# One encoder layer on 8 cores: the front laid out anew (x first, then the K, Q and P weights in shared slots)

## The chip, the cores and the metric

The kernel runs on 8 cores of one Trainium2 chip. Each core has TensorE (PE, the matmuls), VectorE (DVE), ScalarE (ACT), GpSimd (POOL) and SyncE (SP, which here issues nearly all transfers), an on-chip store SBUF, eight PSUM banks of 512 float32 words per partition, and 16 DMA engines that bring data from HBM. The metric is the time of one execution in microseconds, which is that of the slowest core. Cores 0 to 3 lie on one die and cores 4 to 7 on the other.

## The reference

One layer, 1024 tokens of 1024 channels, float32. What is computed:

```python
h = rms_norm(x, norm1_g)
proj = h @ w_in                       # (1024, 1024) @ (1024, 1280): u 512, q 512, k 128, v 128
a = pool_mixer(u)                     # trailing means over 2, 4, 8, 16 tokens, minus u; 128x128 map per group
b = swa_sink_attention(q, k, v)       # 8 query heads, 2 key heads, chunks of 64, window 128, ALiBi, QK norm, sinks
x = x + concat(a, b) @ w_out          # (1024, 1024) @ (1024, 1024)
hid = square(relu(rms_norm(x, norm2_g) @ w_up))     # 1024 -> 4096
x = x + hid @ w_down                  # 4096 -> 1024
```

A query sees its own chunk of 64 tokens and the one before it; a pooled token sees at most 15 tokens before it.

## The kernel before, in words

Each core takes 128 tokens of its own and the 64 before them (192 "keys") and computes the whole layer for them. No core talks to another; each reads all the weights, 45.46 MB in all.

**Pieces.** The weights come as 52 pieces in the order of the table `PIECES`: K (keys and values, 4 pieces of 256 KB), Q (4 of 512 KB), P (the pooled branch, 4 of 512 KB), O (output projection, 4 of 1 MB), U and D (MLP up and down, 1 MB each), then smaller D and L pieces at the end. K0 to K3, Q0 and so on name the first kinds; O1 to O4 are the output pieces in order of use (attention rows and pool rows of the left half of the columns, then of the right half), and U1 to U4 the first four up pieces. SP brings a piece into the ring `raw` of 9 slots; piece i waits until piece i - 9 has been used (the counter `w_used`, which TensorE steps once a piece).

**Splitting.** A float32 product is made of three single-pass products: ScalarE rounds a piece to a short float, its high part (`high_part`, L331), VectorE subtracts it from the piece to get the low part (`low_part`, L497), and TensorE adds high x high, low x high and high x low (`passes`, L691 to L693). A piece in the set `WHOLE` is not split: TensorE multiplies the float32 values themselves (L713, L752, L847), which it runs as two records per product. Before the change K0, K1, Q0, Q1, Q2 and O1 are whole. The activations are split in the same way: `x_gain` (x times the norm's gain, L504) into `x_hi` (L336) and `x_lo` (L509).

**Order of work.** Nothing is scheduled by a program: each engine has a list written out by hand, with waits on counters between the engines. TensorE's list is K0, K1, Q0, Q1, Q2, the sum of squares of x (`sum_squares`, L928), Q3, K2, K3, then P0 to P3, each followed by its share of the 64 tokens before the core's own (`x_halo`, L736 and L737), with the transposes of the normed queries and keys after P1's own part and the attention scores (L784) before P2. Then come the transposes of the probabilities (L820), the pooling (L804, L805), the attention (`attend`, L828), the pool map (`mix`, L813), O1 (L847) to O4, transposes of the new x (`transpose_x1`, L857; the second four lie in the middle of U1, ahead of its third part), and the MLP, from U1 on. The sum of squares is made from `x_sq`, which ScalarE and GpSimd square and GpSimd adds up in three steps (L291).

**VectorE's list** around the head: the softmax's maxima and small terms (`softmax_head`, from L566), its denominators and scaling (`softmax_tail`, to L585), low parts, `b_low` and `a_low`, and `add_x1` (L610), which adds the projection to x and lets `transpose_x1` go. **ScalarE's list**: exponentials (L400), copies out of PSUM, the high parts, `copy_b` (L412), `b_high` (L416), `a_high` (L394), `x1T_high` (L423). Both lists are strictly in order: what stands behind a waiting instruction waits too.

## Time and profile before

| what | value |
|---|---|
| time, 3 runs | 153.86 to 155.49 us, median 155.41 us |
| profiled execution, slowest core (core 1) | span 162.0 us |
| its cores 0 to 3 | spans 160.7 to 162.0 us, clock 0.881 to 0.903 |
| its cores 4 to 7 | spans 154.2 to 157.7 us, clock 0.924 to 0.952 |
| TensorE busy, core 4 | 145.7 us of 154.3 (94%) |
| VectorE, ScalarE, GpSimd busy, core 4 | 114.3, 105.0, 23.8 us |
| moved by DMA | 45.46 MB, 295 GB/s over core 4's span |

The spans are from the first to the last instruction; the profile gives no other time for that execution. The timed runs lie at 153.9 to 155.5 us, like the spans of cores 4 and 5 (154.3 and 154.2 us); the first die ran at a lower clock when it was profiled. Core 4 is therefore read for durations, and core 7, the slowest of its die, beside it. In a timeline a matmul's length overlaps the next one's, so the pace is read from start to start.

### The profile page before, as it was taken

The page shows a single profiled execution, that of the slowest core. Times are in us where ns is not written, and L with a number is a line of the kernel's source. Part 1 is how long each engine was busy: PE and PEld are TensorE (multiplying, and loading weights), DVE is VectorE, ACT ScalarE, POOL GpSimd, SP SyncE. Part 2 cuts the span into 40 slices and gives each one's busy share as a digit, 9 for nine tenths or more (in the row PEclk, how much of TensorE's full clock was granted, in tenths as well). Part 3 has the DMA queues.
Part 4 walks back from the last instruction along what each step waited for, and adds up shares of the span by engine and source line. Part 5 has one row for each costly group of instructions (what it writes and reads, how often), then busy time and mean ns, then how long its engine had stood idle before and what let it go on. Part 6 is the DMA issues. An engine that isn't in the chain of part 4 may idle for free.

```text
span 162.0 us, 2172 instructions; the slowest of 8 cores (154.2 to 162.0 us)
## 1 busy us (share of the span) xinstructions
PE 151.8 (94%) x658; PEld 120.7 (75%) x658; DVE 114.1 (70%) x109; ACT 104.7 (65%) x124; POOL 23.8 (15%) x32
## 2 busy tenths in 40 slices
PE   5787399999999999999999999999999999999993
PEld 2352189787858888888888888888888888888882
DVE  0315994868889779958598677847948939843972
ACT  0045745879798749598759568496595596473900
POOL 4123726981000005500000000000000000000000
PEclk9999978999998889888888888888988889989999
DMA  4899999999999999999999999999999756544003
GB/s 126 183 316 324 344 291 272 340 361 331 353 332 342 338 336 326 346 344 360 338 328 346 344 338 334 352 340 330 334 330 334 265 168 200 190 134 129 0 0 129
DMA packets 9370, 45.46 MB, mean 281 GB/s; under 512 B 1296, under 2 KB 2320, under 8 KB 5264
## 3 DMA queue, kind: packets, MB, share of 16 engines
q1 hardware_dynamic: 9216, 45.32, 84.6%
q8 instruction: 5, 0.08, 0.2%
q14 instruction: 5, 0.04, 0.1%
q10 hardware_dynamic: 144, 0.02, 0.1%
HBM read 44.81 MB, written 0.52 MB: 280 GB/s over the span
## 4 chain that ended last, share of the span: by engine, by line
PE 85%; DMA 7%; SPq 4%; DVE 1%; issue 1%; ACT 0%; DVEq 0%; ACTq 0%
PE bank L691 24%; PE bank L693 24%; PE bank L692 24%; DMA raw<-w 7%; PE bank L884 2%; SPq L239 2%; PE bank L847 2%; SPq L246 1%; PE bank L737 1%; PE bank L736 1%; PE bank L784 1%; DVE low L497 1%; PE bank L804 1%; PE bank L813 1%; PE bank L857 1%
## 5 line engine op out<-in xcount | busy, mean ns | idle before, releaser
L497 DVE TENSOR_TENSOR low<-raw,high 128x2048 fp32r<-128x2048 f32 (+2 forms) x46 | 86.9, 1927 | 21.5 <-ACT high L331 21.5
L331 ACT ACTIVATE high<-raw 128x2048 fp32r<-128x2048 f32 (+2 forms) x46 | 72.3, 1612 | 1.9 <-DMA raw<-w 1.9
L691 PE MATMUL bank<-high,x1T_hi 128*128 128x512 f32 x64 | 27.7, 433 | 0.0
L691 PE MATMUL bank<-high,hT_hi 128*128 128x512 f32 (+1 forms) x68 | 27.6, 406 | 0.0
L693 PE MATMUL bank<-high,hT_lo 128*128 128x512 f32 (+1 forms) x68 | 27.5, 404 | 0.0
L692 PE MATMUL bank<-low,hT_hi 128*128 128x512 f32 (+1 forms) x68 | 27.5, 404 | 0.0
L692 PE MATMUL bank<-low,x1T_hi 128*128 128x512 f32 x64 | 27.0, 421 | 0.0
L693 PE MATMUL bank<-high,x1T_lo 128*128 128x512 f32 x64 | 26.9, 421 | 0.0
L691 PEld LDWEIGHTS bank<-high,hT_hi 128*128 128x128 f32 x68 | 14.1, 208 | 2.6
L692 PEld LDWEIGHTS bank<-low,hT_hi 128*128 128x128 f32 x68 | 14.1, 208 | 2.6
L693 PEld LDWEIGHTS bank<-high,hT_lo 128*128 128x128 f32 x68 | 14.1, 207 | 2.6
L693 PEld LDWEIGHTS bank<-high,x1T_lo 128*128 128x128 f32 x64 | 13.4, 210 | 2.8
L692 PEld LDWEIGHTS bank<-low,x1T_hi 128*128 128x128 f32 x64 | 13.4, 210 | 2.4
L691 PEld LDWEIGHTS bank<-high,x1T_hi 128*128 128x128 f32 x64 | 13.4, 209 | 2.4
L433 ACT ACTIVATE relu<-bank,rinv 128x512 f32<-128x512 f32 x8 | 5.5, 691 | 12.5 <-PE bank L693 11.0
L443 ACT ACTIVATE hT_hi<-bank 128x512 fp32r<-128x512 f32 x8 | 4.8, 598 | 11.9 <-PE bank L884 11.9
L504 DVE TENSOR_TENSOR x_gain<-xT_s,cols_s 128x384 f32<-128x384 f32 x4 | 2.2, 558 | 7.8 <-DMA xT_s<-xT 7.8
L691 PE MATMUL bank<-high,x_hi 128*128 128x512 f32 (+1 forms) x18 | 7.0, 390 | 0.4 <-DVE low L497 0.4
L624 DVE TENSOR_TENSOR hT_lo<-bank,hT_hi 128x512 fp32r<-128x512 f32 x8 | 5.5, 684 | 2.3 <-ACT hT_hi L443 2.3
L693 PE MATMUL bank<-high,x_lo 128*128 128x512 f32 (+1 forms) x18 | 6.9, 385 | 0.0
L692 PE MATMUL bank<-low,x_hi 128*128 128x512 f32 (+1 forms) x18 | 6.8, 380 | 0.0
L752 PE MATMUL bank<-raw,x_gain 128*128 128x512 f32 x12 | 5.8, 604 | 0.9 <-DMA raw<-w 0.9
(113 smaller groups left out, 168.1 us busy)
## 6 DMA issues: line engine op xcount, KB each, us to landing
raw<-w SPq DMA_DIRECT2D x32, 1024.0 KB, 12.1
raw<-w SPq DMA_DIRECT2D x16, 512.0 KB, 7.2
raw<-w SPq DMA_DIRECT2D x4, 256.0 KB, 8.2
xT_s<-xT SPq DMA_DIRECT2D x4, 192.0 KB, 6.3
x_tok<-x SPq DMA_DIRECT2D x1, 512.0 KB, 16.3
pool_map_s<-pool_map SPq DMA_DIRECT2D x1, 256.0 KB, 15.0
y<-x SPq DMA_DIRECT2D x1, 256.0 KB, 2.5
y<-x SPq DMA_DIRECT2D x2, 128.0 KB, 1.8
```

The lines of the kernel that those rows point to most:

```text
L239: sp.dma_start(raw_of(i), src).then_inc(w_in[i % RAW], 16)
L331: nc.scalar.activation(hi_of(i), raw_of(i), ACT.Copy).then_inc(w_hi, 1)
L433: nc.scalar.activation(relu[fb % 2], bank[Z_B[fb % 3]], ACT.Relu, scale=rinv2).then_inc(relu_ready, 1)
L443: nc.scalar.activation(hT_hi[fb % 3], bank[HT_B[fb % 3]].rearrange("p (f n) -> p f n", f=4), ACT.Copy).then_inc(hT_hi_ready, 1)
L497: nc.vector.tensor_tensor(out=lo_of(i), in0=raw_of(i), in1=hi_of(i).bitcast(F32), op=ALU.subtract).then_inc(w_lo, 1)
L624: nc.vector.tensor_tensor(out=hT_lo[fb % 3], in0=bank[HT_B[fb % 3]].rearrange("p (f n) -> p f n", f=4), in1=hT_hi[fb % 3].bitcast(F32), op ...
L691: nc.tensor.matmul(out, a_hi, b_hi, start=first, stop=False)
L692: nc.tensor.matmul(out, a_hi, b_lo, start=False, stop=False)
L693: return nc.tensor.matmul(out, a_lo, b_hi, start=False, stop=last)
L752: last = nc.tensor.matmul(bank[Q_B], x_gain[:, k, own], raw_of(i)[:, half_cols(n)], start=k == 0, stop=k == KT - 1)
L847: last = nc.tensor.matmul(bank[X1_B[dh]], b_T[:, n, :], raw_of(i)[:, n * BANK:(n + 1) * BANK], start=first, stop=final)
L884: last = nc.tensor.transpose(bank[HT_B[fb % 3]][:, f * P:(f + 1) * P], hid[fb % 2][:, f * P:(f + 1) * P], ident)
```

## The change

- `PIECES` has K0 to K3 first, then Q0 to Q3, then P0 to P3; x comes ahead of K2. The twelve front pieces lie in slots 0 to 4 of both rings, several to a slot, each with a semaphore of its own; an output or up piece waits for the last piece of its slot.
- Whole are now K0, K1 and K2 alone. Q0 to Q3 and O1 take three passes. O1 and O2 are split in two halves each (`half_high`, `half_low`).
- x is squared and split in quarters: ScalarE squares all four, GpSimd adds three times 384 elements and once 192. GpSimd builds the pooling bands first, and `rate` is loaded at the start by ScalarE's queue. ScalarE loads its table of functions early (`primer`).
- The rows of `x_halo` are zero but for the 16 nearest tokens; its matmuls keep their size. They are moved behind all of P's own part: P0's share ahead of the scores, the rest behind them.
- The score and attention matmuls of the two key heads alternate; `copy_pooled` moves from VectorE to ScalarE; `band_halo` and `pool_map` come in one transfer.
- The third output piece (O3) is split after `a_high` and `a_low` and no longer before `copy_b`.

```diff
-KEY_VALUE = [("K", j, 0, BANK) for j in range(4)]
-PIECES = KEY_VALUE[0:2] + [("Q", j, 0, 2 * BANK) for j in range(4)] + KEY_VALUE[2:4]
+PIECES = [("K", j, 0, BANK) for j in range(4)]
+PIECES += [("Q", j, 0, 2 * BANK) for j in range(4)]
 PIECES += [("P", j, 0, 2 * BANK) for j in range(4)]
+FRONT = len(PIECES)
...
-WHOLE = {AT["Q", j, 0] for j in range(3)} | {AT["K", j, 0] for j in range(2)} | {AT["O", 1, 0]}
+WHOLE = {AT["K", j, 0] for j in range(3)}
+HALVED = {AT["O", 1, 0], AT["O", 0, 0]}
+FRONT_SLOT = [(0, j * BANK) for j in range(4)] + [(1 + j // 2, j % 2 * 2 * BANK) for j in range(8)]
+LAST_OF_SLOT = {s: max(i for i in range(FRONT) if FRONT_SLOT[i][0] == s) for s in range(5)}
 def split_count(i):
-    return sum(1 for j in range(i + 1) if j not in WHOLE)
+    return sum(1 for j in range(i + 1) if j not in WHOLE | HALVED)
+def slot_of(i, slots):
+    if i < FRONT:
+        return FRONT_SLOT[i]
+    return (5 + i - FRONT) % slots, 0
+def held_before(i, slots):
+    n = 5 + i - FRONT
+    if n - slots < 0:
+        return None
+    return LAST_OF_SLOT[n - slots] if n - slots < 5 else i - slots
...
-                if i >= RAW:
-                    sp.wait_ge(w_used, i - RAW + 1)
                 src = w_d[OFFSETS[i]:OFFSETS[i + 1]].rearrange("(p n) -> p n", p=P)
-                sp.dma_start(raw_of(i), src).then_inc(w_in[i % RAW], 16)
-            with_quarter = {AT["K", 0, 0]: 0, AT["K", 1, 0]: 1, AT["Q", 1, 0]: 2, AT["Q", 2, 0]: 3}
-            for i in range(AT["P", 3, 0] + 1):
-                if i in with_quarter:
-                    j = with_quarter[i]
-                    sp.dma_start(xT[:, 2 * j:2 * j + 2, :], xT_d[j]).then_inc(xT_in[j], 16)
+                if i < FRONT:
+                    sp.dma_start(raw_of(i), src).then_inc(front_in[i], 16)
+                    return
+                if held_before(i, RAW) is not None:
+                    sp.wait_ge(w_used, held_before(i, RAW) + 1)
+                sp.dma_start(raw_of(i), src).then_inc(w_in[slot_of(i, RAW)[0]], 16)
+            def load_quarter(j):
+                sp.dma_start(xT[:, 2 * j:2 * j + 2, :], xT_d[j]).then_inc(xT_in[j], 16)
+            load_quarter(0)
+            load_piece(AT["K", 0, 0])
+            load_quarter(1)
+            load_piece(AT["K", 1, 0])
+            load_quarter(2)
+            load_quarter(3)
+            for i in range(AT["K", 2, 0], AT["Q", 3, 0] + 1):
                 load_piece(i)
             sp.dma_start(dist, dist_d).then_inc(dist_in, 16)
-            sp.dma_start(rate, rate_d.to_broadcast([P, TOK])).then_inc(rate_in, 16)
-            load_piece(AT["O", 0, 0])
-            load_piece(AT["O", 1, 0])
-            sp.dma_start(band_halo, band_halo_d).then_inc(band_halo_in, 16)
-            sp.dma_start(pool_map, pool_map_d).then_inc(pool_map_in, 16)
-            for i in range(AT["O", 0, 0] + 1, FIRST_MLP):
+            for i in range(AT["P", 0, 0], AT["O", 1, 0] + 1):
+                load_piece(i)
+            sp.dma_start(tables, tables_d).then_inc(tables_in, 16)
+            for i in range(AT["O", 1, 0] + 1, FIRST_MLP):
                 load_piece(i)
             sp.dma_start(x_tok, x_d).then_inc(x_tok_in, 16)
...
+            for j in range(1, KT // 2):
+                pool.wait_ge(x_sq_ready, j + 1)
+                if j > 1:
+                    pool.wait_ge(x_sq_sum, j - 1)
+                nc.gpsimd.tensor_tensor(out=x_sq[:, 0:2, :], in0=x_sq[:, 0:2, :], in1=x_sq[:, 2 * j:2 * j + 2, :],
+                                        op=ALU.add).then_inc(x_sq_sum, 1)
+            pool.wait_ge(x_sq_sum, 3)
+            nc.gpsimd.tensor_tensor(out=x_sq[:, 0, :], in0=x_sq[:, 0, :], in1=x_sq[:, 1, :],
+                                    op=ALU.add).then_inc(x_sq_sum, 1)
             pool.wait_ge(band_steps, 2 * GROUPS + 1)
             for g in range(GROUPS):
                 nc.gpsimd.tensor_tensor(out=band[:, g, :], in0=band[:, g, :], in1=ident,
                                         op=ALU.subtract).then_inc(band_steps, 1)
+            inverse_root(var1, rinv1, 3, var1_ready, rinv1_ready)
+            inverse_root(k_var, k_r, 4, k_var_ready, k_r_ready)
+            inverse_root(q_var, q_r, 8, q_var_ready, q_r_ready)
...
-            x_high(0)
-            square_x()
-            x_high(1)
+            sc.dma_start(rate, rate_d.to_broadcast([P, TOK])).then_inc(rate_in, 16)
+            sc.wait_ge(warm, 1)
+            nc.scalar.activation(primer, load[:, 0:1], ACT.Exp).then_inc(primed, 1)
+            for j in range(KT // 2):
+                x_high(j)
+                square_x(j)
+            high_part(3)
             halo_high()
+            high_part(4)
             high_part(5)
+            square_k()
             high_part(6)
             high_part(7)
+            scale_distances(0)
             high_part(8)
+            copy_values()
+            high_part(9)
             square_q()
-            high_part(9)
             high_part(10)
-            square_k()
+            copy_kT()
             high_part(11)
-            scale_distances()
-            copy_values()
+            scale_distances(1)
+            half_high(12, 0)
             copy_qT()
-            copy_kT()
-            high_part(13)
+            half_high(12, 1)
+            copy_u_own()
+            half_high(13, 0)
             exponentials(0)
             exponentials(1)
-            copy_u()
+            copy_u_halo()
+            half_high(13, 1)
             copy_pT(0)
             copy_pT(1)
-            high_part(14)
+            copy_pooled()
             copy_b()
             b_high()
             a_high()
+            high_part(14)
...
-            for j in range(KT // 2):
-                gain_x(j)
+            gain_x(0)
+            gain_x(1)
             x_low(0)
+            gain_x(2)
             x_low(1)
+            gain_x(3)
+            x_low(2)
+            x_low(3)
+            low_part(3)
             halo_low()
+            low_part(4)
             low_part(5)
+            input_variance()
+            key_sums()
             low_part(6)
+            key_norm()
             low_part(7)
-            input_variance()
             low_part(8)
+            low_part(9)
             query_sums()
-            low_part(9)
-            key_sums()
-            query_norm()
-            key_norm()
             low_part(10)
             low_part(11)
+            query_norm()
+            half_low(12, 0)
+            half_low(12, 1)
             softmax_head(0)
             softmax_head(1)
+            half_low(13, 0)
             softmax_tail(0)
             softmax_tail(1)
-            low_part(13)
-            copy_pooled()
-            low_part(14)
+            half_low(13, 1)
             b_low()
             a_low()
+            low_part(14)
             low_part(15)
+            add_x1(0)
             low_part(16)
-            add_x1(0)
+            x1T_low(0)
             low_part(17)
-            x1T_low(0)
             add_x1(1)
             low_part(18)
...
             def score():
                 pe.wait_ge(qT_ready, 1)
                 pe.wait_ge(kT_ready, 1)
-                for s in range(2):
-                    half = slice(s * HD, (s + 1) * HD)
-                    for c in range(2):
-                        for b in range(2):
+                for c in range(2):
+                    for b in range(2):
+                        for s in range(2):
+                            half = slice(s * HD, (s + 1) * HD)
                             a = (2 * c + b) * P
                             last = nc.tensor.matmul(bank[SC_B[s]][:, a:a + P], q_T[half, c, 2 * b:2 * b + 2, :],
                                                     k_T[half, c, :], start=False, stop=c == 1 and b == 1)
-                    last.then_inc(scores_done, 1)
+                            if c == 1 and b == 1:
+                                last.then_inc(scores_done, 1)
...
-            project_kv(0)
-            project_kv(1)
-            for j in range(3):
+            for j in range(4):
+                project_kv(j)
+            project_q(0)
+            sum_squares()
+            for j in range(1, 4):
                 project_q(j)
-            sum_squares()
-            project_q(3)
-            project_kv(2)
-            project_kv(3)
             project_u(0)
-            project_u(1, transpose_qk)
+            transpose_k()
+            project_u(1)
+            project_u(2)
+            project_u(3)
+            transpose_q()
+            project_u_halo(0)
             score_bias()
             score()
-            project_u(2)
-            project_u(3)
+            for j in range(1, 4):
+                project_u_halo(j)
+            pool_own()
             transpose_probs(0)
             transpose_probs(1)
-            pool_tokens()
-            attend(0)
-            attend(1)
+            pool_halo()
+            attend()
             mix()
```

VectorE from the last softmax scaling to the second half of x1, before. `low4` is here the low part of O2, `low5` O3, `low6` O4, `low7` U1, `low8` U2, `low0` U3; `x1` from `bank2` is the left half and from `bank3` the right half:

```order
L585 TENSOR_TENSOR scores1_93<-scores1_93,inv_den1_144 128x256 x2
L497 TENSOR_TENSOR low4_56<-raw4_47,high1_62 128x2048
L591 COPY pooled_T_103<-bank0 128x256 x2
L497 TENSOR_TENSOR low5_57<-raw5_48,high2_63 128x2048
L604 TENSOR_TENSOR abT_lo_89<-b_T_90,abT_hi_88 128x512
L597 SCALAR_TENSOR_TENSOR abT_lo_89<-bank1,cols_s_115,abT_hi_88 128x128 x4
L497 TENSOR_TENSOR low6_58<-raw6_49,high3_64 128x2048
L497 TENSOR_TENSOR low7_59<-raw7_50,high4_65 128x2048
L610 TENSOR_TENSOR x1_87<-bank2,x_tok_86 128x512
L497 TENSOR_TENSOR low8_60<-raw8_51,high5_66 128x2048
L618 SCALAR_TENSOR_TENSOR x1T_lo_75<-bank4,cols_s_115,x1T_hi_74 128x128 x4
L610 TENSOR_TENSOR x1_87<-bank3,x_tok_86 128x512
```

The same stretch of the changed kernel, where `low6` is O2's, `low7` O3's, `low8` O4's, `low0` U1's and `low1` U2's:

```order
L655 TENSOR_TENSOR scores1_93<-scores1_93,inv_den1_144 128x256 x2
L565 TENSOR_TENSOR low6_58<-raw6_49,high0_61 128x1024
L668 TENSOR_TENSOR abT_lo_89<-b_T_90,abT_hi_88 128x512
L661 SCALAR_TENSOR_TENSOR abT_lo_89<-bank1,cols_s_114,abT_hi_88 128x128 x4
L559 TENSOR_TENSOR low7_59<-raw7_50,high1_62 128x2048
L559 TENSOR_TENSOR low8_60<-raw8_51,high2_63 128x2048
L674 TENSOR_TENSOR x1_87<-bank2,x_tok_86 128x512
L559 TENSOR_TENSOR low0_52<-raw0_43,high3_64 128x2048
L682 SCALAR_TENSOR_TENSOR x1T_lo_75<-bank4,cols_s_114,x1T_hi_74 128x128 x4
L559 TENSOR_TENSOR low1_53<-raw1_44,high4_65 128x2048
L674 TENSOR_TENSOR x1_87<-bank3,x_tok_86 128x512
```

O3's low part has moved behind `abT_lo`, and U2's low part now stands between `x1T_lo` of the left half and the right half of x1. On ScalarE the stretch after the exponentials reads, in the changed kernel (`high0` is O2's second half, `high1` O3's, `high2` O4's, `high3` U1's, `high4` U2's):

```order
L433 ACTIVATE u_halo_102<-bank3,rinv1_120 128x512
L373 ACTIVATE high0_61<-raw6_49 128x1024
L457 ACTIVATE probs_T0_94<-bank4 128x512
L457 ACTIVATE probs_T1_95<-bank7 128x512
L437 ACTIVATE pooled_T_103<-bank0 128x512
L462 ACTIVATE b_T_90<-bank5 128x512
L466 ACTIVATE abT_hi_88<-b_T_90 128x512
L444 ACTIVATE abT_hi_88<-bank1,cols_s_114 128x128 x4
L366 ACTIVATE high1_62<-raw7_50 128x2048
L366 ACTIVATE high2_63<-raw8_51 128x2048
```

Before, O3's high part (`high2_63<-raw5_48`) stood ahead of `b_T`, and four whole high parts (O4, U1, U2, U3) lay between `abT_hi` and the first `x1T_hi`; now five do (O3, O4, U1, U2, U3).

## Rows read from the trace of the kernel before

**Rows 1.** All cores of the profiled execution: span, mean granted clock.

```profile
core 1: 162.0 us, clock 0.893
core 4: 154.3 us, clock 0.952
core 7: 157.7 us, clock 0.924
```

**Rows 2.** Core 4 by stretches; the first row names the columns.

```profile
core 4: us, PE busy (x) PEld busy (x) DVE busy (x) ACT busy (x) POOL busy (x), PEclk, DMA share, GB/s
21.10:24.40 3.30, 3.30 (x13) 2.92 (x13) 2.50 (x7) 1.61 (x3) 0.87 (x1) 0.50 0.92 230
21.20:29.70 8.50, 8.50 (x44) 7.59 (x43) 5.62 (x14) 5.47 (x10) 4.94 (x5) 0.81 0.90 231
56.60:151.60 95.00, 95.00 (x433) 79.01 (x431) 76.29 (x50) 70.07 (x63) 4.72 (x2) 0.95 0.88 300
```

**Rows 3.** Timeline of core 4, TensorE: start us, length us, operation, idle before.

```profile
19.16 0.79 PE L928 MATMUL bank<-ones,x_sq 128*128 128x1 f32 x8 [2.67 <-POOL x_sq L291]
...
31.97 1.71 PE L784 MATMUL bank<-k_T,q_T 64*128 64x128 f32 x16
...
41.59 1.09 PE L828 MATMUL bank<-probs_T,values 128*64 128x256 f32 x8
...
43.61 3.63 PE L847 MATMUL bank<-raw,b_T 128*128 128x512 f32 x8
...
47.30 0.39 PE L692 MATMUL bank<-low,abT_hi 128*128 128x512 f32 x1
47.53 0.40 PE L693 MATMUL bank<-high,abT_lo 128*128 128x512 f32 x1
```

**Rows 4.** Timeline of core 4, VectorE.

```profile
21.85 1.22 DVE L497 TENSOR_TENSOR low<-raw,high 128x1024 fp32r<-128x1024 f32 x1
...
33.23 0.69 DVE L566 TENSOR_REDUCE s_max<-bank 128x4 f32<-128x512 f32 x1 [1.03 <-PE bank L784]
...
38.13 0.76 DVE L585 TENSOR_TENSOR scores<-scores,inv_den 128x256 f32<-128x256 f32 x2
...
47.07 4.49 DVE L497 TENSOR_TENSOR low<-raw,high 128x2048 fp32r<-128x2048 f32 x2 [0.66 <-ACT high L331]
51.48 0.69 DVE L610 TENSOR_TENSOR x<-bank,x_tok 128x512 f32<-128x512 f32 x1
...
55.36 1.13 DVE L618 SCALAR_TENSOR_TENSOR x1T_lo<-bank,cols_s,x1T_hi 128x128 fp32r<-128x128 f32 x4 [0.99 <-ACT x1T_hi L423]
```

**Rows 5.** Timeline of core 4, GpSimd and below it ScalarE.

```profile
14.22 4.79 POOL L291 TENSOR_TENSOR x_sq<-x_sq 128x768 f32<-128x768 f32 x3 [5.87 <-ACT x_sq L341]
...
29.09 3.49 POOL L303 TENSOR_SCALAR band<-rate_s 128x128 f32<-128x128 f32 x4
...
19.41 1.06 ACT L331 ACTIVATE high<-raw 128x1024 fp32r<-128x1024 f32 x1 [1.00 <-DMA raw<-w]
...
42.83 0.60 ACT L412 ACTIVATE b_T<-bank 128x512 f32<-128x512 f32 x1 [0.78 <-PE bank L828]
...
44.05 1.12 ACT L394 ACTIVATE abT_hi<-bank,cols_s 128x128 fp32r<-128x128 f32 x4
45.05 3.73 ACT L331 ACTIVATE high<-raw 128x2048 fp32r<-128x2048 f32 x2
...
52.31 1.92 ACT L331 ACTIVATE high<-raw 128x2048 fp32r<-128x2048 f32 x1 [0.79 <-DMA raw<-w]
54.14 1.12 ACT L423 ACTIVATE x1T_hi<-bank,cols_s 128x128 fp32r<-128x128 f32 x4
```

**Rows 6.** Timeline, TensorE, second transposes of x1: core 4, then core 7.

```profile
58.10 0.70 PE L857 MATMUL bank<-ident,x 128*128 128x128 f32 x4
...
59.63 0.70 PE L857 MATMUL bank<-ident,x 128*128 128x128 f32 x4
```

**Rows 7.** Page of core 4, part 2: GB/s in 40 slices of the span.

```profile
GB/s 102 192 328 322 338 326 134 311 344 343 341 353 346 333 342 353 327 355 340 344 331 363 321 363 308 272 321 338 359 329 344 353 336 324 357 308 152 0 0 136
```

189 lines of the change are left out of this document (98 added, 91 removed).

## The prediction

> **What bounds the kernel now.** I read the list of cores first, then the time in stretches, then the timelines of one core around the front, engine by engine. The slowest core of the profiled execution needed 162.0 us, but cores 4 to 7 lie at the level of the timed runs [rows 1]; I sum against core 4, 154.3 us, which is 1.1 us under the median of 155.41, and look at core 7, 157.7 us, beside it. The reader is to see in [rows 2] that from the first up piece on TensorE is busy for all of 95.0 us of 95.0, at a mean clock of 0.95. So the MLP has one length, which this change doesn't touch, and starting it x us earlier ends the kernel x us earlier, as long as ScalarE, VectorE and the transfers keep ahead. The point to follow is the second group of x1's transposes, in the middle of U1: it starts at 58.10 on core 4 and at 59.63 on core 7 [rows 6]. All of the working goes to where this point lands.
>
> In front of it, TensorE had one long wait: 2.67 us for GpSimd's sums, ahead of the sum of squares [rows 3]. Behind that wait its clock was granted at 0.50 for 3.3 us [rows 2], the 1.2 GHz level, which costs some 1.65 us.
>
> **Part 1, TensorE's own work.** A three-pass matmul of 512 columns starts 0.23 us after the one before it (47.30 to 47.53, [rows 3]), so 1.38 us for a 512 KB piece and 2.76 for a 1 MB piece. The whole O1 takes from 43.61 until its last record, 3.63 us with that record's overhang, so about 3.46 of pace or 0.43 a record. Thus O1 in three passes saves 0.7 us; three whole Q pieces (4 records of 0.43, 1.73) become 1.38, saving 1.05; K2 goes the other way, 1.38 to 1.73, costing 0.35. The halo matmuls keep their size: zeros cost what tokens cost. Alternating heads: the eight score matmuls last 1.71 us [rows 3], and 16 records of 128 columns at 0.43 for 512 are 1.72, so nothing overlaps in the old order, and the rows can't show the new one; the bounds are 0 and half, 0.85, and I take 0.8, since consecutive matmuls now use other rows of the array. The Trainium skill, in "TensorE: Matmul & The Clock Gate", part 3 on packing, says that matmuls on different row groups run together, almost at the length of one; by it the gain would be the full half, by the row alone nothing. TensorE alone would gain 0.7 + 1.05 - 0.35 + 0.8 = 2.2 us, the wait of 2.67 and perhaps the slow clock's 1.65. That is 6.5 us, if it never had to wait elsewhere. It will.
>
> **Part 2, to the scores.** The x quarters and K come at the same place or earlier; K0 and K1 cost what they did. P0 has the same bytes ahead of it as before but for 128 KB of distances, so it lands near 19.4 again, where its high part started [rows 5], and Q3 one and a half microseconds sooner or more. GpSimd adds 1344 elements in 4.79 us now [rows 5]. Its new list adds the same three times 384 and once 192: 4.8 to 5.9 us, behind the bands. With x complete two transfers sooner I take the sums as done at 15.4, and the sum of squares right behind Q0, ending at 17.1 on TensorE instead of 19.95 (19.16 + 0.79, [rows 3]). From there VectorE carries the chain. Between it and the scores stand six low parts of 1.22 us [rows 4], 7.3 us, and the small steps for variances, sums and key norm: the stretch 21.2 to 29.7 held 5.62 us of VectorE work [rows 2], of which two low parts are 2.44 and the query norm about 0.75, so 2.4 remain, with semaphore gaps an estimated 3.3. That gives 17.1 + 7.3 + 3.3 = 27.7 for the low part of P3. Behind it TensorE needs P3 (1.38), the query transposes (0.55), P0's halo share (4 x 0.23) and the two bias matmuls (0.5), 3.4 in all: scores at 31.1 against 31.97 now, 0.9 earlier. So 2.9 us won at the sum of squares shrink to 0.9, since VectorE now has all eight front pieces' splits behind it in one row, and the Q splits are new.
>
> **Part 3, from the scores to the output projection.** Now the first maximum is taken at 33.23 [rows 4], 1.26 after the scores begin. In the new order both heads' scores end together, at 32.0 with the overlap, but O1's second half is split first: its high part waits behind the copy of the transposed queries (31.6), its low part takes 1.22, and the first maximum starts at 32.9. That is 0.3 earlier than now; the 0.9 are mostly gone. Then O2's first half, 1.22 again, stands between the maxima and the scaling. From the first maximum to the end of the scaling it is 5.66 us now (33.23 to 38.13 + 0.76, [rows 4]); with the half split in between, of which an estimated 0.3 fits into VectorE's waits for the exponentials, 6.6: the end is 39.5 against 38.89. On TensorE the transposes end 0.5 later, near 40.0; four halo matmuls of the pooling follow, 0.9; then the attention (1.0 from 41.59 to 42.61, [rows 3]). I give the attention no gain from alternating: its eight records already fit into 1.0 us, where 8 records of 256 columns at 0.43 for 512 would be 1.7. So the attention ends near 42.0 against 42.7, since the rest of the pooling now lies under the softmax. `b_T` then starts at 42.15 instead of 42.83 [rows 5], and `a_high` runs 43.4 to 44.5 instead of 44.05 to 45.17: 0.65 earlier. O1 now needs `b_low` (0.6 for `b_high`, 0.7 for `b_low`), where the whole one took `b_T`: it starts at 44.2 instead of 43.61, and the 0.7 of Part 1 brings it level, to 47.0.
>
> **Part 4, to the second transposes.** ScalarE's high parts of 1 MB pace at 1.87 us (45.05 for 3.73, [rows 5]). Four stood between `a_high` and `x1T_high`, and the last waited for its data until 52.31 [rows 5]. Now five stand there. The data comes sooner: in the seventh slice of core 4's row the transfers moved 134 GB/s for 3.86 us [rows 7], where 340 is usual, since SP waited for slots. The new slots leave SP unblocked until U1, so that hole of 2.3 us closes and U3 lands near 50, before ScalarE reaches it at 52. ScalarE: 44.5 + 5 x 1.87 = 53.9, then `x1T_high` to 55.0 (1.12, [rows 5]). Now it ended at 55.26. So the transfers won 2.3 us and the fifth split took most of it. VectorE waits for that, does `x1T_low` until 56.2 (1.13, [rows 4]), and then, by the new order, U2's low part (half of 4.49, 2.28) ahead of x1's right half (0.69): 58.5 and 59.2. The transposes start at 59.3. In the old order U2's low part lay in the hole between x1's left half (51.48) and `x1T_low` (55.36). TensorE comes to this point at 58.1 to 58.2 with O1 to O4 (4 x 2.76, the transposes 0.5, some 0.9 for the lower clock, then U1's first half), so it waits 1.1 us. Result for core 4: 59.3 against 58.10, **1.2 us later**. Core 7 was at 59.63 since it was slowed by its clock; a chain through VectorE and ScalarE doesn't care for TensorE's clock, so it lands at 59.3 too, 0.3 us earlier. The slowest core sets the time; between -0.3 and +1.2 I take +0.5, and 155.41 + 0.5 is **155.9 us**. Each term that came from an estimate (GpSimd's sums, the gaps in the small steps, the landings) moves this by up to 1 us, so this case alone has 154.2 to 157.6.
>
> Behind that point nothing changes in kind. The MLP's transfers are 2 to 3 us ahead of where they were, and hide behind a TensorE that was never kept waiting there; that is worth nothing.
>
> **Rivals.**
> *The front is bound by data and TensorE after all (faster).* If VectorE's small steps hide behind TensorE more than I think, the head ends where TensorE's count of Part 1 puts it. The whole 6.5 us can't arrive, because the five high parts and the order on VectorE stay: with `a_high` ending at 42.0 instead of 44.5 (2.5 of the 6.5), the point lands at 56.8, 1.3 us before core 4's and 2.8 before core 7's. Taking the slowest: 152.9 us. For it speaks the wait and the slow clock, which were real; against it that the splits of Q0 to Q2 and O1 are new work for VectorE, 3.7 + 2.4 us, ahead of the same point. 0.27.
> *GpSimd's sums come late (slower).* The band work now stands ahead of the sums; it must wait for `rate`, and its first four steps took 3.49 us beside a busy VectorE [rows 5]. If `rate` lands at 6 instead of 5 and each step is slowed as it was, the sums end at 17.6 instead of 15.4; this becomes decisive once they end after Q0 on TensorE, 16.3. Everything behind moves by 1.3, and the queries' and keys' roots, all GpSimd's, by as much again at worst: 157.2 to 158.2; 157.7 us. 0.2. The Trainium skill, in "SBUF — State Buffer", section "SBUF: two separate sides", says that GpSimd and VectorE share a pair of ports that one of them locks for a whole instruction; the x splits are where the two now meet, and by that rule this case would be the likelier one.
> *The slow clock moves to the output projection (slower).* TensorE will wait some 1.8 us before the transposed probabilities and 1.3 before O1. Behind a wait of 2.67 its clock stood at 0.50 for 3.3 us. If that stretch now falls on O1 and O2, it costs 1.65 us, of which the wait of 1.1 us in Part 4 can take up a part; if it takes up 0.5, 157.0 us. Against it: both gaps are shorter than that wait. 0.1.
> *The change does what it says but the point isn't the bound* (nothing moves, 155.4): within the main case.
>
> **How the numbers follow.** Main case 0.43, the rivals 0.27, 0.2, 0.1. A measurement of this kernel tells 1% from no change, 1.55 us: below 153.86, above 156.96. The main case gives 0.03 faster, 0.32 same, 0.08 slower; the faster rival 0.22 faster and 0.05 same; the two slower ones 0.09 same and 0.21 slower. Together 0.25 faster, 0.46 same, 0.29 slower. The range reaches from 152.9, the faster rival, to 158.0, the late sums, and leaves out about a tenth at either end.
>
> **What would show it.** Right: sum of squares near 16.3, scores near 31.1, `a_high` ending near 44.5, no ScalarE wait for data before `x1T_high`, TensorE idle about 1 us just before the second transposes, put down to VectorE's x1, and 95 us from U1's third part on. Wrong: the first maximum before 32, or the wait before the transposes gone with the point ahead of 57.5 (first rival); the sum of squares waiting for GpSimd beyond 17 (second); a 0.50 clock after 38 (third).

## The result and the profile after

The changed kernel took **173.68 us** (median of 4 runs, 173.14 to 174.36) against 154.85 us beside it (4 runs, 153.86 to 155.49): ratio 1.1229, 95% interval 1.1154 to 1.1304. The forecast was 155.9 us with 158.0 as its upper end. Two things of different size made up the 18.8 us, and the list of cores of the changed kernel's profiled execution (173.39 us) shows the larger at once; its columns are those of [rows 1]:

```profile
core 1: 171.4 us, clock 0.856
...
core 3: 156.0 us, clock 0.989
...
core 6: 169.9 us, clock 0.863
core 7: 171.1 us, clock 0.854
```

Cores 0, 1, 6 and 7 ran at a lower granted clock and needed 170 to 171 us; core 3 needed 156.0. In the other three executions the cores at 170 us were 4 and 5, then 2 to 7, then 0, 1, 6 and 7: always whole pairs (0,1), (2,3), (4,5), (6,7), and at least one in each of the four. The stretches of core 1, then one of core 3 (columns as in [rows 2]):

```profile
45.50:48.90 3.40, 3.40 (x16) 2.26 (x12) 0.39 (x1) 1.71 (x3) 0.00 (x0) 0.50 1.00 340
48.90:57.80 8.90, 8.44 (x38) 6.89 (x38) 7.03 (x9) 8.65 (x9) 0.00 (x0) 1.00 1.01 331
57.80:171.40 113.60, 109.58 (x449) 91.37 (x447) 81.52 (x57) 72.56 (x68) 4.69 (x2) 0.81 0.74 247
...
57.80:156.00 98.20, 94.25 (x443) 78.00 (x442) 79.28 (x57) 70.81 (x67) 4.69 (x2) 1.00 0.83 283
```

From 57.8 us to its end core 1 had a clock of 0.81, between the 0.50 (1.2 GHz) of the short stretches and the full 2.4 GHz. The other three cores that fell did so at 57.6 (core 0), 56.6 (core 6) and 56.4 us (core 7). The kernel before also had stretches at 0.81, but they ended. Core 4 of its profile had two, the first from ahead of the MLP into it and the second inside it, and they make the mean of 0.95 in [rows 2]:

```profile
50.80:65.80 15.00, 15.00 (x63) 12.54 (x62) 13.25 (x16) 11.37 (x15) 4.42 (x2) 0.81 0.99 338
66.00:87.10 21.10, 21.10 (x100) 17.45 (x99) 17.66 (x11) 18.06 (x16) 0.10 (x1) 1.00 1.00 343
87.30:102.20 14.90, 14.90 (x61) 12.41 (x60) 11.07 (x6) 10.78 (x10) 0.00 (x0) 0.81 0.99 315
```

The Trainium skill, in "TensorE: Matmul & The Clock Gate", Part 1, tells of a peak-current limiter that takes a whole die to 13/16 once a third core on it runs dense matmuls. The level, 0.81, agrees with the trace; the reach does not, since core 3 stood at 1.00 on the die where cores 0 and 1 stood at 0.81.

The smaller part is the front. It is read on core 3, which had no low clock but for 8 to 12 us. TensorE, columns as in [rows 3], with the answers to [rows 3, 6]:

```profile
19.70 0.79 PE L993 MATMUL bank<-ones,x_sq 128*128 128x1 f32 x8 [0.69 <-POOL x_sq L342]
...
35.95 1.16 PE L848 MATMUL bank<-k_T,q_T 64*128 64x128 f32 x16
...
42.27 0.76 PE L889 MATMUL bank<-ident,scores 128*128 128x128 f32 x4 [1.32 <-DVE scores L655]
...
48.72 0.47 PE L760 MATMUL bank<-high,abT_hi 128*128 128x512 f32 x1 [1.39 <-DVE abT_lo L668]
...
62.98 0.63 PE L922 MATMUL bank<-ident,x 128*128 128x128 f32 x4 [1.28 <-DVE x L674]
```

Scores at 35.95 instead of 31.97, the second transposes at 62.98 instead of 58.10. Alternating the heads did shorten the scores, 1.71 to 1.16 us. GpSimd, then VectorE, of the same core (the answers to [rows 4, 5]):

```profile
7.83 2.37 POOL L325 TENSOR_SCALAR band<-rate_s 128x128 f32<-128x128 f32 x4 [4.09 <-DMA rate_s<-rate]
...
13.16 4.86 POOL L339 TENSOR_TENSOR x_sq<-x_sq 128x384 f32<-128x384 f32 x3
18.16 1.39 POOL L342 TENSOR_TENSOR x_sq<-x_sq 128x192 f32<-128x192 f32 x1
```

```profile
20.60 0.16 DVE L590 TENSOR_SCALAR var<-bank 128x3 f32<-128x3 f32 x1 [1.50 <-PE bank L993]
...
24.34 0.61 DVE L613 SCALAR_TENSOR_TENSOR k_n<-bank,rinv,k_r 128x128 f32<-128x128 f32 x2 [0.97 <-POOL k_r L320]
...
28.75 0.69 DVE L619 TENSOR_REDUCE q_ss<-q_sq 128x8 f32<-128x512 f32 x1 [0.41 <-ACT q_sq L419]
...
31.22 1.23 DVE L559 TENSOR_TENSOR low<-raw,high 128x1024 fp32r<-128x1024 f32 x1 [0.23 <-ACT high L366]
...
58.91 1.13 DVE L682 SCALAR_TENSOR_TENSOR x1T_lo<-bank,cols_s,x1T_hi 128x128 fp32r<-128x128 f32 x4 [1.01 <-ACT x1T_hi L473]
59.95 2.28 DVE L559 TENSOR_TENSOR low<-raw,high 128x2048 fp32r<-128x2048 f32 x1
62.15 0.68 DVE L674 TENSOR_TENSOR x<-bank,x_tok 128x512 f32<-128x512 f32 x1
```

GpSimd was idle until 7.83 for `rate`, did the bands, and came to the sums at 13.16; VectorE then has six low parts and the small steps until 32.45, and at 59.95 U2's low part holds up the right half of x1, for which TensorE pauses.

From the second transposes to the end core 3 took 93.0 us (62.98 to 156.0), core 1 106.9 (64.51 to 171.4), core 4 before 96.2. So of core 1's 17.1 us over core 4's 154.3, the front holds 6.4 and the MLP's clock 10.7; against an MLP at full clock (93.0) the low clock costs 13.9.

The experiments ran in five later measurements, each with the kernel before beside it, and how often cores fell to 0.81 differed between them. So the executions are counted, and the ratios leave out those in which a pair of cores ran at the low clock.

### The profile page after: what moved, and what is told of

Same layout as the page of the kernel before. It is cut to its first block, busy times and chain, and to the rows that moved or that the text cites. A ratio compares the mean times of both kernels' runs of the same rounds, so it can differ in the third digit from the quotient of the medians.

```text
span 171.4 us, 2209 instructions; the slowest of 8 cores (156.0 to 171.4 us)
## 1 busy us (share of the span) xinstructions
PE 156.1 (91%) x664; PEld 125.8 (73%) x664; DVE 118.3 (69%) x114; ACT 110.6 (65%) x136; POOL 24.7 (14%) x33
## 4 chain that ended last, share of the span: by engine, by line
PE 67%; DVE 7%; issue 7%; ACT 6%; POOL 5%; DMA 4%; SPq 1%; DVEq 0%; ACTq 0%; POOLq 0%
PE bank L760 20%; PE bank L762 20%; PE bank L761 20%; DMA xT_s<-xT 4%; ACT high L366 4%; POOL x_sq L339 3%; PE bank L949 2%; DVE low L559 1%; PE bank L882 1%; POOL k_r L320 1%; PE bank L898 1%; DVE s_max L636 1%; POOL x_sq L342 1%; ACT x1T_hi L473 1%; ACT high L373 1%
## 5 line engine op out<-in xcount | busy, mean ns | idle before, releaser
L559 DVE TENSOR_TENSOR low<-raw,high 128x2048 fp32r<-128x2048 f32 (+2 forms) x47 | 88.4, 1917 | 24.0 <-ACT high L366 24.0
L760 PE MATMUL bank<-high,hT_hi 128*128 128x512 f32 (+1 forms) x68 | 28.5, 419 | 0.0
L760 PE MATMUL bank<-high,x1T_hi 128*128 128x512 f32 x64 | 28.5, 445 | 0.0
L761 PE MATMUL bank<-low,hT_hi 128*128 128x512 f32 (+1 forms) x68 | 28.4, 417 | 0.0
L762 PE MATMUL bank<-high,hT_lo 128*128 128x512 f32 (+1 forms) x68 | 28.4, 417 | 0.0
L762 PE MATMUL bank<-high,x1T_lo 128*128 128x512 f32 x64 | 27.7, 433 | 0.0
L760 PEld LDWEIGHTS bank<-high,hT_hi 128*128 128x128 f32 x68 | 14.8, 218 | 2.7
L762 PEld LDWEIGHTS bank<-high,hT_lo 128*128 128x128 f32 x68 | 14.8, 218 | 2.7
L760 PE MATMUL bank<-high,x_hi 128*128 128x512 f32 (+1 forms) x20 | 8.0, 401 | 3.5 <-DVE low L559 3.5
L782 PE MATMUL bank<-raw,x_gain 128*128 128x256 f32 x24 | 7.0, 462 | 3.1 <-DMA raw<-w 3.1
L782 PEld LDWEIGHTS bank<-raw,x_gain 128*128 128x128 f32 x24 | 5.7, 241 | 4.6 <-issue 3.6
L760 PEld LDWEIGHTS bank<-high,x_hi 128*128 128x128 f32 x20 | 3.7, 187 | 5.9 <-issue 5.5
```

The source lines that it names most:

```text
L559: nc.vector.tensor_tensor(out=lo_of(i), in0=raw_of(i), in1=hi_of(i).bitcast(F32), op=ALU.subtract).then_inc(w_lo, 1)
L760: nc.tensor.matmul(out, a_hi, b_hi, start=first, stop=False)
L761: nc.tensor.matmul(out, a_hi, b_lo, start=False, stop=False)
L762: return nc.tensor.matmul(out, a_lo, b_hi, start=False, stop=last)
L782: last = nc.tensor.matmul(out, x_gain[:, k, tokens], raw_of(i)[:, n * 2 * P:(n + 1) * 2 * P], start=k == 0, stop=k == KT - 1)
```

## Experiments on the clock

How many executions had at least one pair of cores at a mean clock of 0.81 to 0.89 with spans of 164 to 174 us:

| measurement | kernel | pause before the second transposes | executions | with such a pair |
|---|---|---|---|---|
| A | before | no | 7 | 0 |
| A | 1, all gaps filled | no | 4 | 0 |
| A | 3, VectorE's old order | no | 5 | 0 |
| A | 2, sums first | yes | 5 | 2 |
| A | 4, O1 whole | yes | 4 | 2 |
| B | before | no | 13 | 1 |
| B | 5, the changed kernel | yes | 9 | 7 |
| B | 6, before with the new order | yes | 11 | 8 |
| B | 7, only this pause filled | no | 4 | 0 |
| B | 8, all but this pause filled | yes | 6 | 4 |
| C | before | no | 13 | 12 |
| C | 9 to 16 | no | 37 | 37 |
| D | before; 17; 18 | no | 10; 6; 11 | 0; 0; 0 |

(A ran on one chip, B on another, C, which is two measurements, and D on a third. The changed kernel unedited ran in B alone. Only the profiled execution of each kernel has a trace; for the others a core is taken to have stayed at 0.81 because of its mean and its span. In the two profiles of D no core stayed at 0.81, but all had stretches at it. The executions of D have means of 0.87 to 0.96 and spans up to 165 us, and are counted as 0 for their traces' sake, though one pair of the kernel before, at 0.873 and 0.884 with 164.5 us, meets the limits above by its numbers. One more execution of the kernel before took 794 us and is left out.)

**1. Every gap of TensorE's filled.** Dummy matmuls of 512 bf16 columns, 37 in all: 4 ahead of the sum of squares, 8 of Q2, 6 of Q3, 6 and 2 of the probabilities' transposes, 4 of O1, 7 of the second transposes of x1.

```diff
+            warm_up(4)
             sum_squares()
...
-            up(FIRST_MLP, {2: lambda: transpose_x1(1)})
+            up(FIRST_MLP, {2: lambda: (warm_up(7, Z_B[2]), transpose_x1(1))})
```

> The changed kernel with dummy bfloat16 matmuls (37 of 512 columns, results unused) put where TensorE stands idle: 4 before the sum of squares, 8 and 6 before Q2 and Q3, 6 and 2 around the transposes of the probabilities, 4 before O1, 7 before the second transposes of x1. Theory A (the idle gaps of the new front are what brings four of eight cores to a granted clock of 0.81 from about 57 us to the end): the 0.50 stretches at 43 to 53 us vanish, no core stays at 0.81 to its end, slowest core near 160 us, time near 161. Theory B (the low clock has nothing to do with the gaps): the front takes as long as now, within 1 us, and some pair of cores stays at 0.81 for over 100 us; time 172 to 175.

161.27 us against 157.75 (ratio 1.0226, 1.0165 to 1.0286). No pair at 0.81; no core had a 0.50 stretch between its scores and its end but for the last microseconds. The loss of 12% in the first measurement is 2.3% here. The unedited changed kernel was not run beside it, so this run by itself doesn't show that the filled pauses did it.

**3. VectorE's old order at x1.**

```diff
-            x1T_low(0)
             low_part(17)
+            x1T_low(0)
             add_x1(1)
```

> The changed kernel with one swap on VectorE: U2's low part ahead of x1T_low of the left half, as before the change. The wait of 1.7 to 1.8 us ahead of the second transposes of x1 goes, since they no longer stand behind 2.3 us of splitting: point 1.5 to 1.8 us sooner on every core. Clock by theory A: that was the last gap before the low clock holds, but it lies behind its start (57 us), so nothing changes; time 171 to 173. Theory C (two cores of a pair that meet in step draw the low clock): no change either.

161.19 us, ratio 1.0179 (1.012 to 1.0237); no pair at 0.81 in 5. That is a miss: every theory in the expectation left the low clock in place, since in the first profile it had begun ahead of this pause. The second transposes of core 7 wait no more:

```profile
62.25 0.60 PE L922 MATMUL bank<-ident,x 128*128 128x128 f32 x4
```

Here the 0.50 stretches near 45 us stayed on four cores. So the one line that makes the pause in U1 became the candidate, and next it was put in and taken out by itself.

**5. The changed kernel again.**

> The changed kernel, unedited, on the chip and in the rounds of the other three, so that how often its cores fall to the granted clock of 0.81 is known there. Theory A (a gap of some 1.7 us in the middle of U1, ahead of the second transposes of x1, lets the clock of a pair of cores fall and stay at 0.81): pairs of cores at a mean clock near 0.86 and spans of 170 to 172 us in most executions, time 171 to 174 us. Theory B (the chip of the first measurement alone does this): no such pair, time 161 to 163 us, the front's lateness alone.

Theory A: median 173.04, pairs at 0.86 to 0.89 in 7 of 9, with 170.9 to 174.4 us; the two others took 162.87 and 165.23. The kernel before beside it 157.9.

**6. The kernel before with the new order** (the edit of experiment 3 the other way round).

> The kernel before with one exchange on VectorE: the low half of x1's transposes ahead of U2's low part, as in the changed kernel. The only thing it adds is the gap in U1. Theory A: a gap of 1.4 to 1.9 us before the second transposes, and in some executions pairs of cores at a clock near 0.86 until the end, with spans above 165 us; the others 1.5 to 2 us slower than before. Theory B: no such pair; 1.5 to 2 us slower than before, ratio 1.01.

Pairs in 8 of 11, with 168.1 to 173.1 us; the other three 157.78, 158.3 and 159.06, ratio 1.003 (0.9972 to 1.0089). One exchange of two VectorE steps gives the old kernel the low clock as often as the changed kernel has it in B. (In one of the eight the pair stood at 0.815 and 0.821, so low from near the start on, like the one such execution of the unedited kernel before; the pause, at 60 us, can't have begun that.) The pause by itself costs 0.5 us or nothing, less than expected. It is seen on core 1:

```profile
60.00 0.63 PE L857 MATMUL bank<-ident,x 128*128 128x128 f32 x4 [1.28 <-DVE x L610]
```

**7. Only this pause filled** (the last line of experiment 1 alone).

> The changed kernel with seven dummy matmuls of 512 bf16 columns just ahead of the second transposes of x1, and nowhere else; they compute nothing that is used. Theory A: no pair of cores at 0.81 in any execution, time 161 to 163 us, though the gaps of the front stand as they were. Rival (the gaps of the front do it, or any of them): pairs at a mean clock of 0.86 as often as in the unedited kernel, 171 to 174 us.

161.75 us, 0 of 4, ratio 1.0264 (1.0198 to 1.0329). The seven dummies stand where the pause was (core 5), and the gaps of the front were as before:

```profile
62.03 1.68 PE L985 MATMUL bank<-load 128*128 128x512 bf16 x7
63.55 0.60 PE L922 MATMUL bank<-ident,x 128*128 128x128 f32 x4
```

**8. All filled but this one** (experiment 1 without its last line).

> The changed kernel with the 30 dummy matmuls in the front's gaps (before the sum of squares, before Q2 and Q3, before both groups of the probabilities' transposes, before O1), and the gap in U1 left open. Theory A: pairs at a mean clock of 0.86 in some executions, 171 to 174 us there. Rival: none, and 161 us as with all gaps filled.

171.29 us, 4 of 6; the two others 160.4 and 160.85. In its profile core 0 fell at 68 us, after the pause at 61.8 to 63.1; core 2 had the same pause and did not. The first row is core 0's, the second core 2's:

```profile
68.00:169.00 101.00, 98.56 (x404) 82.43 (x402) 70.76 (x45) 64.02 (x55) 2.84 (x2) 0.81 0.77 250
...
68.00:156.00 88.00, 85.11 (x402) 70.72 (x400) 69.95 (x45) 63.73 (x55) 2.52 (x2) 1.00 0.85 282
```

In A and B together: with the pause 23 of 35 executions, without it 1 of 33. In B the pause was put in by itself (experiment 6) and filled by itself (7), so there it is what brings the low clock on. It is not always enough: 12 of 35 escaped.

It is not what happened in the first measurement, whose time was forecast. All four low cores of that profile fell 5 to 7 us ahead of their own pause, which starts at 62.2 to 63.1 us; the rows are those of cores 0, 6 and 7, and core 1 is above:

```profile
57.70:62.00 4.30, 4.30 (x18) 3.49 (x16) 3.29 (x6) 2.95 (x6) 0.00 (x0) 0.81 1.02 339
56.70:62.00 5.30, 5.30 (x24) 4.26 (x22) 4.16 (x6) 3.79 (x6) 0.00 (x0) 0.81 1.00 348
56.50:62.00 5.50, 5.50 (x25) 4.60 (x24) 4.57 (x7) 5.30 (x7) 0.00 (x0) 0.81 1.02 344
```

The means of the executions without a trace point the same way, as an estimate: a core of 170 us that fell at 57.6 has a mean of 0.875 (core 0 here), one of 169.3 that fell at 68.0 has 0.888 (core 0 of experiment 8). No low core of the first measurement's four executions is above 0.876; experiments 2, 4, 5, 6 and 8 have low cores at 0.887 to 0.890. So there seem to be two kinds of fall. The kind behind the pause is seen in the trace of experiment 8, and in the rest of A and B by the counts and the means. The other kind, at 56 to 58 us in the first measurement, comes without the pause too: in C the kernels without it fell in 37 of 37 executions and the kernel before in 12 of 13, in the profiles at 11 to 31 us or at 51 to 60. What starts it isn't shown, and it isn't the chip alone: on one chip, the kernel before had low pairs in 6 of 6 executions of C's second measurement and none that stayed in D, 8 minutes later. For both kinds the trace has the clock, not its reason.

**17. The pause in the kernel before, filled** (edits of 6 and 7 on the kernel before).

> The kernel of the sixth run (the kernel before with the low half of x1's transposes ahead of U2's low part) and seven dummy matmuls in the gap that this makes; they compute nothing that is used. If the pause of TensorE there brings on the granted clock of 0.81, none or one of its executions has a pair of cores near 0.86 on a chip where the unedited kernel before has none, against 8 of 11 in the sixth run, and it takes 1 us more than the kernel before. If the order on VectorE does it by another way, pairs near 0.86 in most executions. On a chip where the kernel before falls itself, this run tells nothing.

165.79 us against 164.52; no pair stayed low, but in D nothing did. It stays open there whether the unfilled one would have.

## Experiments on the front

Start of the sum of squares and of the scores in the profiled executions, the median over the cores at full clock from 12 us until the scores (for the kernel before and 6, 16, all cores; each has a 0.50 stretch behind the sum of squares on most of them):

| kernel | sum of squares | scores | cores |
|---|---|---|---|
| before | 19.0 | 31.8 | 8 |
| 6, before with the new order (front untouched) | 19.5 | 32.4 | 8 |
| changed (first profile and 5 agree) | 19.8 | 36.0 | 5, 4 |
| 3, VectorE's old order | 19.9 | 36.2 | 7 |
| 2, rate behind distances, bands ahead of the queries' root | 17.8 | 37.4 | 4 |
| 13 = 3 + bands behind the queries' root | 19.2 | 35.4 | 6 |
| 9 = 13 + rate behind P3 | 17.4 | 33.9 | 2 |
| 10 = 3 + distances behind P3 | 19.9 | 37.0 | 3 |
| 11 = 9 + 10 | 17.5 | 34.6 | 6 |
| 12 = 11 + O1 whole | 17.6 | 34.7 | 4 |
| 14 = 12 + Q0 to Q2 whole | 17.5 | 34.0 | 7 |
| 15 = 14 + scores ahead of P3 | 17.4 | 32.7 | 6 |
| 16, before with rate at the start | 20.4 | 33.2 | 8 |
| 18, before with its wait filled | 19.5 | 30.5 | 6 |

The first two rows make the gap look smaller than it is. The 0.50 stretch slows most cores of the old front ahead of the scores; core 0 of the profile before had none, and its scores began at 29.84:

```profile
19.00:30.00 11.00, 10.61 (x65) 8.82 (x65) 9.58 (x18) 8.18 (x15) 6.90 (x6) 1.00 0.80 269
...
29.84 1.71 PE L784 MATMUL bank<-k_T,q_T 64*128 64x128 f32 x16
```

Core 6 of experiment 17, whose front is also the old one, had none either and its scores at 31.04. So at full clock on both sides the changed kernel's scores come 5 to 6 us later, not 4.

**2. Sums ahead of the bands.**

```diff
+            sp.dma_start(rate, rate_d.to_broadcast([P, TOK])).then_inc(rate_in, 16)   # behind the distances
...
             inverse_root(k_var, k_r, 4, k_var_ready, k_r_ready)
+            (bands, all 13 steps)
             inverse_root(q_var, q_r, 8, q_var_ready, q_r_ready)
```

> The changed kernel with the rate transfer back on SyncE's queue behind the distances, and GpSimd's list with the sums of x squared first and the pooling bands behind the keys' root. If the early rate transfer and the bands ahead of the sums are what delays the front: K0 lands near 5.2 instead of 7.5, the sum of squares runs at 16.5 instead of 19.8, the second transposes of x1 start 2.5 to 3.5 us sooner on every core (60 to 61 where they were 63 to 64.5). If the front is bound by VectorE's list instead: under 1 us sooner. For the clock, theory A (gaps) says fewer gaps, so perhaps fewer cores at 0.81; theory B says 172 minus the front's gain.

164.57 us (161.58 to 174.96, two of the five with a low pair). The sum of squares came 2 us sooner, the scores 1.4 later: the bands now stood ahead of the queries' root. GpSimd of core 0:

```profile
22.34 2.86 POOL L339 TENSOR_SCALAR band<-rate_s 128x128 f32<-128x128 f32 x4
...
32.64 1.67 POOL L321 TENSOR_TENSOR q_r<-q_var,minus_half 128x8 f32<-128x8 f32 x1
```

**4. O1 whole.**

```diff
-WHOLE = {AT["K", j, 0] for j in range(3)}
-HALVED = {AT["O", 1, 0], AT["O", 0, 0]}
+WHOLE = {AT["K", j, 0] for j in range(3)} | {AT["O", 1, 0]}
+HALVED = {AT["O", 0, 0]}
... (O1's half splits out, O3 split ahead of copy_b and b_low)
```

> The changed kernel with O1 multiplied whole in float32 again, its half splits gone, and O3 split ahead of copy_b as before the change. The output projection starts 1 us sooner, a whole O1 takes 0.7 more, and ScalarE has four high parts instead of five between a_high and x1T_high, so the second transposes start 1 to 2 us sooner. If the power of the three-pass O1 has a part in the low clock (theory D), the number of cores at 0.81 to the end drops; by theories A and B it doesn't, and the time is 171 to 173.

166.09 us (160.31 to 171.86, two of the four with a low pair). Executions without one: ratio 1.0172 (1.0111 to 1.0233), as experiment 3. O1 started 1.7 us ahead of the end of `a_high` instead of with it (47.5 and 49.2 on core 2); by the second transposes, 62.8 on that core, nothing was left of it, where 1 to 2 us were expected. The pause in U1 stayed.

**9. Rate behind P3, bands behind the queries' root.**

```diff
-            sc.dma_start(rate, rate_d.to_broadcast([P, TOK])).then_inc(rate_in, 16)
...
             load_piece(AT["P", 3, 0])
+            sp.dma_start(rate, rate_d.to_broadcast([P, TOK])).then_inc(rate_in, 16)
...
             inverse_root(q_var, q_r, 8, q_var_ready, q_r_ready)
+            (bands)
```

> The changed kernel with U2's low part back ahead of the low half of x1's transposes (the edit of the third experiment, 161.19 us and a ratio of 1.0179 there), and with the rate table's transfer behind P3 on SP and the band work behind the queries' root on GpSimd, as the kernel before has both. Theory D (what holds the scores at 36 us is the landing of P0 to P3, at 22.8 to 27.5, not GpSimd's sums): the sum of squares comes 2 to 2.5 us sooner, at 17 to 17.6, K0 lands at 5 instead of 7.5, and the scores come only 0.5 to 1 us sooner, at 35.2; ratio 1.012 to 1.015. Theory S (GpSimd's late sums are passed on whole): the scores come 2 to 2.5 us sooner, at 33.7, and the ratio is near 1.003.

171.58 us against 169.51, nearly all executions of both at low clock, so only the marks count. K0 landed at 4.4 on core 7. Sum of squares 2.5 sooner, scores 2.3 sooner (on core 7; on two cores in all): what the second theory said, not the first. GpSimd and TensorE of core 7:

```profile
8.55 1.17 POOL L330 TENSOR_TENSOR x_sq<-x_sq 128x384 f32<-128x384 f32 x1 [4.81 <-ACT x_sq L385]
...
13.34 0.86 POOL L333 TENSOR_TENSOR x_sq<-x_sq 128x192 f32<-128x192 f32 x1
...
17.20 0.71 PE L994 MATMUL bank<-ones,x_sq 128*128 128x1 f32 x8
...
33.64 1.16 PE L849 MATMUL bank<-k_T,q_T 64*128 64x128 f32 x16
```

**10. Distances behind P3.**

```diff
-            sp.dma_start(dist, dist_d).then_inc(dist_in, 16)     # ahead of P0; now behind P3
... (scale_distances(0) on ScalarE from behind high_part(7) to behind copy_kT)
```

> The changed kernel with the same exchange on VectorE, and with the transfer of the distances (128 KB) behind P3 instead of ahead of P0, the scaling of them behind the keys' copy on ScalarE. Theory D: P0 lands some 1.7 us sooner, at 21, and the scores come 1 to 1.7 us sooner, at 34.5 to 35; ratio 1.008 to 1.012. Theory S: the scores stay at 36, since the sum of squares stays at 19.8; ratio 1.018.

174.16 us. P0 landed 1.6 us sooner (21.2 on core 3), and the scores not sooner at all, 37.0: P's landing was not the bound here, with the sum of squares still at 19.9.

**11. Both.**

> Both edits of the two runs before together: rate and distances behind P3, sums ahead of the bands. Theory D: P0 lands at 20 and the scores come at 33, second transposes of x1 at 59.5 to 60; ratio 0.998 to 1.004. Theory S: as with the rate moved alone. If the low parts on VectorE are the bound by then, the scores come at 34 and the ratio is 1.006.

172.74 us. Scores at 34.6, nearest to the case in which VectorE's low parts are the bound. Of the 3.6 us between 32.4 (experiment 6) and 36.0, 1.4 were back.

**12. O1 whole too**, with O3 split ahead of `copy_b` as in experiment 4.

> The run before with O1 multiplied whole, so that neither of its halves is split on ScalarE and VectorE ahead of the softmax. If the splits of O1 hold the chain of the softmax: first maximum 0.5 to 1.2 us sooner, O1 starting 1.3 us sooner, and the second transposes 0.5 to 0.7 us sooner after TensorE's 0.7 more for the whole matmuls; ratio 0.994 to 1.0. If they lie in VectorE's idle time: 0.7 us slower than the run before.

173.58 us. Scores 34.7; the first maximum followed their start by 1.3 us (34.8 after 33.5 on core 3) instead of 1.7; O1 started at 45.5 there, 1.6 ahead of `a_high`'s end. Its cores at full clock spanned 152.4 to 154.7 us; those of the kernel before in that measurement 149.9 to 153.1.

**13. The order on GpSimd alone.**

```diff
-            (bands ahead of the sums)
             (sums, roots of x, keys, queries)
+            (bands)
```

> The changed kernel with U2's low part back ahead of the low half of x1's transposes, and with the band work behind the queries' root on GpSimd; the rate table's transfer stays where the change put it, at the start on ScalarE's queue. Read on cores at full clock. If the order on GpSimd makes the sum of squares late: K0 still lands at 7.5, and the sum of squares comes at 17.5 to 18, scores at 34.5. If the transfer at the start does, by pushing x and K0 back by 2.3 us: sum of squares at 19.3 or later, scores at 36.

172.79 us against 171.42. Sum of squares at 19.2, scores at 35.4: nearer to the second reading. The quarters of x are added 2 us later than in experiment 9, and TensorE no longer waits for GpSimd, done at 16.3. Its last wait is for K3's low part on VectorE, and from there it runs K3, Q0 and the sum of squares without a pause (core 0):

```profile
10.69 1.15 POOL L328 TENSOR_TENSOR x_sq<-x_sq 128x384 f32<-128x384 f32 x1 [6.95 <-ACT x_sq L383]
...
15.46 0.86 POOL L331 TENSOR_TENSOR x_sq<-x_sq 128x192 f32<-128x192 f32 x1
...
16.12 0.36 PE L760 MATMUL bank<-high,x_hi 128*128 128x256 f32 x1 [1.19 <-DVE low L559]
...
19.32 0.71 PE L993 MATMUL bank<-ones,x_sq 128*128 128x1 f32 x8
```

So two causes lay behind one mark: the order kept GpSimd until 19.55, and the transfer kept x, with it VectorE's splits, and with them TensorE until 19.2. Taking away the order alone shows 0.7 us of the 2.5; the transfer alone was not tried on the changed kernel.

**14. Q0 to Q2 whole.**

```diff
-WHOLE = {AT["K", j, 0] for j in range(3)} | {AT["O", 1, 0]}
+WHOLE = {AT["K", j, 0] for j in range(3)} | {AT["Q", j, 0] for j in range(3)} | {AT["O", 1, 0]}
```

> The twelfth run's kernel (both tables behind P3, sums ahead of the bands, O1 whole; scores at 33.5 to 34.9 on its cores at full clock) with Q0 to Q2 multiplied whole as in the kernel before: three splits fewer on ScalarE and VectorE, 3.7 us of VectorE. If VectorE's low parts carry the front: scores 1 to 1.5 us sooner, at 32.5 to 33.5, O1 as much. If they stood in its idle time: scores unchanged or up to 0.5 later, TensorE's 1.05 us more partly shown.

173.26 us. Scores 0.7 us sooner; about half the 1 to 1.5 expected. The freed time of VectorE is in part spent waiting: on core 1 it stands idle for 3.72 us ahead of the variances, 1.25 for the keys' root and 1.45 for P3's high part.

**15. Scores ahead of P3.**

```diff
-            low_part(11)
             query_norm()
+            low_part(11)
...
             project_u(2)
-            project_u(3)
             transpose_q()
             project_u_halo(0)
             score_bias()
             score()
+            project_u(3)
```

> The run before with the queries' transposes and the scores ahead of P3 on TensorE (query norm ahead of P3's low part on VectorE), where the kernel before has them ahead of P2 and P3. If the waiting for the last pooling piece is what is left: scores 1 to 1.5 us sooner again, at 31.5 to 32, level with the kernel before; the second transposes at 57.5 to 58.5, and on cores at full clock spans equal to the kernel before or up to 1 us shorter. If the queries' root on GpSimd is the bound: scores 0.3 us sooner.

173.63 us. Scores at 32.7, another 1.3 us, and level with the kernel before where its clock is at 0.50 on the way (31.8 and 32.4), still behind its cores at full clock (29.84 and 31.04). Part of what is left is the queries' root on GpSimd, for which VectorE of core 1 waits 2.06 us:

```profile
29.53 0.75 DVE L630 SCALAR_TENSOR_TENSOR q_n<-bank,rinv,q_r 128x512 f32<-128x512 f32 x1 [2.06 <-POOL q_r L322]
```

Every core was at low clock behind the scores, so its second transposes (60.7 and later) say nothing on the rest.

**16. The kernel before with rate at the start.**

```diff
-            sp.dma_start(rate, rate_d.to_broadcast([P, TOK])).then_inc(rate_in, 16)
...
             sc.dma_start(cols, cols_d).then_inc(cols_in, 16)
+            sc.dma_start(rate, rate_d.to_broadcast([P, TOK])).then_inc(rate_in, 16)
```

> The kernel before with one edit: the rate table's transfer (128 rows of the same 512 bytes) at the start on ScalarE's queue instead of behind the distances on SP. If it pushes the first transfers back: K0 lands at 7 to 7.5 instead of 5, and as the front of this kernel is bound by x and GpSimd's sums at its start, the scores come 1.5 to 2 us later; ratio 1.008 to 1.013. If that hides behind GpSimd: ratio 1.000.

172.85 us against 171.42. K0 landed at 7.1 (core 4) instead of 5.2; the sum of squares at 20.4, 0.9 to 1.4 later than in the two profiles of that front (before and 6), the scores 0.8 to 1.4 later, where 1.5 to 2 were expected. The three profiles come from different measurements, so the shift of the landing is the sure part.

**18. The kernel before with its wait filled.**

```diff
+            warm_up(9)
             sum_squares()
```

> The kernel before with nine dummy matmuls of 512 bf16 columns (1.94 us) in TensorE's wait of 2.67 us for the sum of squares, ahead of it; they compute nothing that is used. If that wait brings on the 0.50 clock behind it: no such stretch at 20 to 27 us on any core, Q3's multiply ends 0.8 to 1.6 us sooner, the scores 0.5 to 1.5 us sooner, and so the kernel: ratio 0.991 to 0.997, faster than both kernels. If what follows hides that clock behind VectorE and GpSimd: ratio 1.000.

The idle time ahead of the sum of squares is 0.33 us on core 5, and no core has a stretch at 0.50 between 12 and 30 us; the rows are core 2's, of this kernel and then of experiment 6's for the same time:

```profile
19.00:30.00 11.00, 10.58 (x65) 9.09 (x66) 9.58 (x18) 8.15 (x16) 5.51 (x6) 1.00 0.95 236
```

```profile
19.00:30.00 11.00, 10.09 (x54) 9.13 (x55) 8.07 (x16) 6.66 (x12) 5.27 (x6) 0.84 0.93 309
```

Scores at 30.5 instead of 31.8 and 32.4 in the profiles before, and 32.6 (all cores) in experiment 17, which has the same front and ran in the same measurement: 1.2 us or more sooner. The time was 164.02 us (11 runs, 163.35 to 165.8) against 164.52 (163.29 to 166.4): 0.3% at most, in a measurement where all cores spent much of the MLP at 0.81. Whether the gain at the scores reaches the end on cores at full clock was not seen. No version ran clearly faster than the kernel before.

## Why the prediction was wrong

**"The MLP has one length, which this change doesn't touch."** This is the step that failed. [Rows 2] showed 95.0 us at a mean clock of 0.95 and I read it as a property of the work. The work is 93.0 us at full clock (core 3 after, and 93.0 to 93.8 on every core of the changed kernel and its variants at full clock from there on) and 106.9 at 0.81. In B, and by the count in A, the change does touch which of them it is, through the 1.3 us of idle time in the middle of U1. I had forecast that pause (1.1 us, put down to VectorE's x1), and priced it at its length. But in the measurement that was forecast, the four low cores fell 5 to 7 us ahead of that pause; what started the low clock there stays open, and so does whether the change had a part in it, beyond 4 of 4 executions with it and none of the kernel before's timed ones without it. What was at hand: the two stretches at 0.81 of core 4, shown above, which I had seen and let stand as a mean of 0.95, and cores 0 to 3 at 161 to 162 us [rows 1], which I set aside.

**Part 1.** Alternating gave 0.55 us, neither nothing nor the half (0.85), where I took 0.8. The paces held. The 0.50 clock left the stretch behind the sum of squares on seven of eight cores, as counted (core 2 had it from 20.5 to 27.3), but came back at 43 to 54 us on five.

**Part 2: the second miss, 4.9 us at the scores.** Sum of squares at 19.70, forecast 16.3. I had `rate` at 5 and the sums done at 15.4; `rate` landed at 7.7 and the sums ended at 19.55, after 6.4 us (13.16 to 19.55, where I had 4.8 to 5.9) behind the bands. That the same transfer pushes K0 back from 5.2 to 7.5 us, and x with it, was no term of the sum. P0, which I had landing near 19.4, landed at 22.8; by experiment 10 that alone did not hold the scores. From there to the end of P3's low part I had 10.6 us; it took 12.0 (20.49 to 32.45), with the waits for `k_r`, `q_sq` and a high part in the rows above. The order of the sum, six low parts in one row behind the sum of squares, was right, and experiments 14 and 15 priced it: 0.7 for the Q splits, 1.3 for P3.

**Part 3 held.** From the scores to the end of `a_high`: forecast 13.4, measured 12.75 (35.95 to 48.70), the first maximum 1.7 after the scores' start (37.68), forecast 1.8. O1 began at 48.72, behind `abT_lo`'s first part.

**Part 4 held.** Five high parts in 9.13 us, forecast 9.35, and none waited for data:

```profile
47.58 1.12 ACT L444 ACTIVATE abT_hi<-bank,cols_s 128x128 fp32r<-128x128 f32 x4
48.58 9.13 ACT L366 ACTIVATE high<-raw 128x2048 fp32r<-128x2048 f32 x5
57.66 1.14 ACT L473 ACTIVATE x1T_hi<-bank,cols_s 128x128 fp32r<-128x128 f32 x4
```

From `a_high` to the second transposes 14.3 us, forecast 14.8. So the relay from the scores on was right to 0.7 us in each part, 1.2 us too long in all (28.2 forecast, 27.0 measured), and stood 3.7 us too late.

**The rivals.** "GpSimd's sums come late" (0.2) had the right mechanism with a price of 1.3 us, where the sum of squares moved 3.4. Of the shared ports that it speaks of, no run here isolates anything. "The slow clock moves to the output projection" (0.1) happened on five of eight cores (0.50 from 45.5 to 48.9 on core 1, O1 starting 0.7 later than on core 3). On core 4, at 0.50 from 43.4 to 53.7, the scores began at 35.70, like core 3's, and the second transposes at 66.11, 3.1 later. So the sentence that the chain through VectorE and ScalarE doesn't care for TensorE's clock, from which I had core 7 at 59.3 like core 4, did not hold either. Neither of the two, nor any other case, spoke of 0.81, and the faster rival had nothing for it. With the front alone, the changed kernel lies at 162.87 against 157.9 in experiment 5, 5 us slower, where the range allowed 2.6. Two sums of the rivals don't come out: 2.8 us off 155.41 is 152.6 and not 152.9, and 157.2 and 1.3 more is 158.5 and not 158.2; neither changes the answer.

## What to carry to other kernels

Price a pause of TensorE ahead of a long dense stretch not only at its length but at what the clock may do behind it (in B seven of the changed kernel's nine executions took 8 to 12 us more than its best), and list every core's clock in every execution before taking one stretch's length as fixed. Put small tables behind the first data, even when something early wants them: a 64 KB table of 128 small rows delayed the first weights by 2 us. When two things end near the same mark, taking one away shows little; undo both, then each. And compare the marks of two fronts on cores at the same clock.

## What was not expected of the hardware

- A granted clock of 0.81 held by pairs of cores, not by a die, until the end, from 56 to 58 us in the first profile, from 68 in experiment 8, from 11 to 60 in C: the MLP takes 106.9 us instead of 93.0. Neighbouring pairs of the same die stood at 1.00.
- Its frequency for one and the same kernel: 0 of 7, 1 of 13, 12 of 13 executions in different measurements, and in D, on the chip of the 12 of 13, a third pattern, stretches on all cores.
- A pause with 1.28 us of idle time, made by exchanging two VectorE steps, went with a rise from 1 of 33 to 23 of 35 executions in A and B; seven useless matmuls in the pause took it away (0 of 4).
- Nine useless matmuls in a wait of 2.67 us removed the 0.50 stretch behind it and brought the scores 1.2 us forward.
